# Eight-core decoder step on four working cores: the odd core of each pair works, not the even one

**Trace summary.** One profiled execution on the slowest core, in us unless ns is written; L12 is line 12 of the kernel. 1 busy time (PEld: TensorE's weight loads), 2 busy tenths in 40 slices (PEclk: granted clock), 3 DMA queues, 4 the chain that ended last, 5 costly groups with the idle time before them and its releaser, 6 DMA issues.

```text
span 583.4 us, 12083 instructions; the slowest of 8 cores (6.8 to 583.4 us)
## 1 busy us (share of the span) xinstructions
PE 537.8 (92%) x5751; PEld 201.7 (35%) x5751; DVE 50.2 (9%) x96; ACT 48.9 (8%) x125; POOL 15.0 (3%) x27
## 2 busy tenths in 40 slices
PE   4699999999999699699999999999999999975995
PEld 3263355656322232122333333344443333311221
DVE  1030015212000400010010010010101000000002
ACT  3110015100100410010000010010100100000001
POOL 3000300000000000000000000000000000000000
PEclk9799999999999799899999999999999999998899
DMA  7999999899989888689999999999999999986501
GB/s 289 415 420 346 391 410 392 298 315 353 336 316 335 319 271 333 225 324 398 416 418 422 420 420 384 326 315 379 406 420 421 421 421 412 407 268 215 217 28 61
DMA packets 29616, 199.51 MB, mean 342 GB/s; under 512 B 3515, under 2 KB 3725, under 8 KB 8960
## 3 DMA queue, kind: packets, MB, share of 16 engines
q1 hardware_dynamic: 28368, 195.57, 87.0%
q0 software_dynamic: 1056, 2.96, 1.4%
q10 hardware_dynamic: 144, 0.22, 0.1%
HBM read 197.24 MB, written 1.50 MB: 341 GB/s over the span
## 4 chain that ended last, share of the span: by engine, by line
PE 73%; DMA 24%; DVE 1%; ACT 1%; SPq 1%; issue 0%; DVEq 0%
PE ps L570 64%; DMA ring<-in_weights 24%; PE ps L565 5%; PE ps L491 2%; DVE hp L861 0%; DVE hpg L864 0%; PE ps L665 0%; PE ps L649 0%; PE ps L654 0%; ACT h_op L481 0%; PE ps L628 0%; SPq L266 0%; DVE y_sb L882 0%; DVE zg L761 0%; ACT junk L374 0%
## 5 line engine op out<-in xcount | busy, mean ns | idle before, releaser
L570 PE MATMUL ps<-ring,xf 128*32 128x512 f32 (+1 forms) x2304 | 232.5, 565 | 7.4 <-DMA ring<-in_weights 6.6
L570 PEld LDWEIGHTS ps<-ring,xf 128*32 128x32 f32 x2304 | 74.7, 111 | 162.8 <-issue 145.8
L570 PE MATMUL ps<-ring,h_op 128*32 128x512 f32 x1056 | 119.0, 610 | 10.8 <-DMA ring<-in_weights 10.8
L570 PE MATMUL ps<-ring,xt 128*32 128x256 f32 x1536 | 89.4, 389 | 6.3 <-DMA ring<-in_weights 6.3
L570 PEld LDWEIGHTS ps<-ring,h_op 128*32 128x32 f32 x1056 | 34.0, 112 | 94.6 <-issue 73.2
L570 PEld LDWEIGHTS ps<-ring,xt 128*32 128x32 f32 x1536 | 49.5, 112 | 42.0 <-DMA ring<-in_weights 7.2
L570 PE MATMUL ps<-ring,mix 128*32 128x512 f32 x384 | 42.0, 593 | 1.1 <-DMA ring<-in_weights 1.1
L565 PE MATMUL ps<-ring,xt 128*32 128x512 f32 x224 | 27.8, 594 | 0.0
L570 PEld LDWEIGHTS ps<-ring,mix 128*32 128x32 f32 x384 | 12.0, 110 | 29.8 <-issue 22.2
L761 DVE TENSOR_TENSOR zg<-ps,gain 128x512 f32<-128x512 f32 x6 | 4.0, 687 | 166.3 <-PE ps L570 166.2
L374 ACT ACTIVATE junk<-ps 128x512 f32<-128x512 f32 x6 | 3.6, 597 | 160.0 <-PE ps L570 157.8
(11 more groups left out here) (127 smaller groups left out, 118.3 us busy)
## 6 DMA issues: line engine op xcount, KB each, us to landing
ring<-in_weights SPq DMA_DIRECT2D x160, 1024.0 KB, 28.4
ring<-in_narrow SPq DMA_DIRECT2D x32, 768.0 KB, 13.8
x_q<-in_x_in SPq DMA_DIRECT2D x1, 1024.0 KB, 13.9
x_q<-in_x_in SPq DMA_DIRECT2D x1, 768.0 KB, 5.3
gain<-in_gains POOLq DMA_DIRECT2D x1, 768.0 KB, 14.1
bias<-bias_rows POOLq DMA_DIRECT2D x2, 384.0 KB, 9.4
out_y_q<-y_sb SPq DMA_DIRECT2D x3, 256.0 KB, 2.1
kc<-in_cache_k POOLq DMA_DIRECT2D x1, 256.0 KB, 7.3
```

The source lines that it names most:

```text
L570: mm = nc.tensor.matmul(acc(s_, g)[GN * j:GN * j + GN], operand(s_, g, k), ring[:, c % RING, at:at + n], start=opens, stop=k == last, skip ...
```

**Starting point.**

- time, median of 3 runs: 580.86 us (577.2, 580.86, 585.29)
- span of the profiled execution, slowest core (core 4): 583.4 us
- its PE busy: 537.8 us, 92%
- its DVE, ACT, POOL busy: 50.2, 48.9, 15.0 us
- HBM read, mean: 197.24 MB, 341 GB/s
- ring of weights: chain of waits, PE L570 and DMA: 64% and 24%
- span of cores 0, 2, 4, 6: 562.4, 564.5, 583.4, 571.2 us

**Computes.**

```python
xn = rms_norm(hp, norm_pre_mix[l])
q, k, v, gb, gc, hc = split_proj(xn @ w_in[l])
a = swa_prompt(q, k, v, attn_sinks[l], bias_band, mask_band)
u = gc * hc
c = gb * causal_conv(u_ext, conv_w[l], L)
mix = jnp.concatenate([a, c], axis=-1) @ w_out[l]
hp = hp + rms_norm(mix, norm_post_mix[l])
hp = hp + rms_norm(swiglu(rms_norm(hp, norm_pre_ffn[l]), w_gate[l], w_up[l], w_down[l]),
                   norm_post_ffn[l])
```

**Modification.** The test in `working` compares the core's number modulo 2 with 1 in place of 0, and the outputs are taken from cores 1, 3, 5 and 7. The list of inputs by core and the instructions inside `working` stay the same.

```diff
+WORKING = 1
...
         def working(engine):
 
-            return engine.If(engine.partition_id() % STEP == 0) if STEP > 1 else nullcontext()
+            return engine.If(engine.partition_id() % STEP == WORKING) if STEP > 1 else nullcontext()
...
-    got = [{name: x[f"out_{name}"] for name in outputs} for x in r.results[::STEP]]
+    got = [{name: x[f"out_{name}"] for name in outputs} for x in r.results[WORKING::STEP]]
```

**After the run.** Change in run time: -4.3%.

The kernel after took 558.05 us, median of 4 runs (557.12 to 558.39), against 582.72 us of before, median of 4 (577.2 to 585.29). The ratio is 0.9574, with a 95% interval of 0.9503 to 0.9646: faster by 4.3%. Before took between 567 and 590 us over all its runs of this study.

What follows compares the result with a forecast made beforehand. The prediction took TensorE, fed by weights, to bound the kernel. It added 0 us for TensorE work and transfers to the earlier 580.9 us, forecasting about 580 us, range 565 to 594 us.

Steps and rivals of the forecast that it cites:

- TensorE bounds the kernel: Whole kernel: TensorE sets the time, and its feed of weights decides how far a core falls behind.
- The gap of 21.0 us between core 4 and core 0: Before the change, on equal data: core 0 took 562.4 us and core 4 583.4 us, put down to interrupted feed.
- two stretches with a fallen feed: Core 4 against core 0: 277 against 349 GB/s at 200 to 250 us; 322 against 471 matmuls at 500 to 550 us.
- The 241 matmuls behind: Core 4's shortfall over both stretches, at 0.106 us each: 25.6 us, the whole gap and a little more.
- The expected terms on the path: Working core's path: no instruction or byte removed, so 0 us of TensorE work and 0 us of transfers.
- The time is the worst of four: Across four workers: a draw without an interruption gives about 565 us, the usual draw 580.9 us.
- The mirror case: Odd cores' feed: fewer interruptions there would give 565 us; faster by over 2% had chance 0.17.

**Why the prediction was wrong.**

The main cause: in the kernel before, the odd core of each pair had nothing to do and ended after 7 to 8 us, and some time behind that end one of the 16 lanes that bring the even core's weights ran at half pace, on the slowest core for some 60 us twice in the run. A transfer lands in 16 parts, and TensorE has to wait for the last, which came up to 35.1 us behind the other fifteen. Once that is more than the ring's lead, the time that a landed chunk lies ready before it is used, TensorE stands still. Work on the odd core was hardly disturbed when the even one had ended (2.9 us at most on three of the four odd cores after the change, 13.2 us on the fourth). With the work left on the even cores and the odd ones kept at VectorE multiplications to the end, the kernel took 558.22 us, against 558.05 us after the change; with the workers on cores 0, 3, 4 and 7 of one execution, core 4 took 580.6 us and core 7 555.8 us.

- **"TensorE bounds the kernel, and its feed of weights decides how far a core falls behind."** Right. With three quarters of every second wide chunk left out of the transfers the even cores took 554.7 and 554.8 us, the pace of the odd ones. Between the slowest cores of the two traces the waits for weights (19.5 us) and TensorE's longer busy time (8.2 us, some 6.3 us of it the lower clock) make up the 27.4 us.
- **The gap of 21.0 us between core 4 and core 0 lies in two stretches with a fallen feed, at idle time and a lower clock.** Right as far as it went: waits for weights fell from 24.8 us to 5.3 us and PE busy by 8.2 us. But the feed didn't fall as a whole, and in the later stretch, from 500 to 550 us, the row that the prediction read has 269 GB/s on core 4 against 253 GB/s on core 0: what fell there was the matmuls, 322 against 471. The mean rate was 410 GB/s from 484 to 500 us, while the loss was being built up, and a low rate, 241 GB/s from 516 to 532 us and the 277 GB/s from 200 to 250 us that the prediction took as the disturbance, came only once the ring's lead was used up and the fifteen quick lanes had no free slot to fill. The 241 matmuls behind, priced at 25.6 us, agree with the gap of 21.0 us only roughly.
- **"The expected terms on the path are therefore 0 us of TensorE work and 0 us of transfers."** This is the step that failed. It rested on the idle partner being out of the way once it had ended after 7.8 us, and on both cores of a pair being alike. In its place the runs showed a late sixteenth part on the even cores, which goes when the odd core works or is kept busy. It is worth 583.4 - 556.0 = 27.4 us between the slowest cores of the two traces. A partner that ended at 200.6 us put the first late part at 270 us, one that ended at 7 us at 80 us, and one that ran to the end at none.
- **The time is the worst of four, and the interruptions are drawn by chance, much the same on either core.** Wrong as to the odd cores. Of ten odd workers traced with an ended even partner only one showed a sixteenth part more than 4 us late, at most 13.2 us (core 1 after the change), and it cost nothing: 555.6 us. Of seventeen even workers traced with an ended odd partner fifteen did. That the four even cores lay 21 us apart while the program was the same for all was a sign of a cause outside the program, and it was read as noise that stays.
- **The mirror case, fewer interruptions on the odd cores, gives 565 us.** Right in kind, and taken as a side case at 0.17. The size was off too: core 0's 562.4 us was used as the undisturbed time, while core 0 had a sixteenth part 22.6 us late in it, at 445 us, where undisturbed cores have only 17 to 22 us of lead. Undisturbed is 555 to 556 us. The range began at 565 us and missed the 558.05 us.

The Trainium skill, "DMA: Bandwidth & Descriptors", section "iDMA fabric — 4 AXI ports for 8 engines, asymmetric across TPBs", describes a like asymmetry, measured on trn2: a load stream on the even core of a pair drops from 408.7 to about 290 GB/s beside full-rate HBM reads by GpSimd's own DMA engines, whichever core issues them, and one on the odd core keeps its 408.7. The traces agree with the side that suffers (core 4 at 580.6 us, core 7 at 555.8 us in one execution); that the traffic is of that kind no run here shows. The same section says, within what it calls an unconfirmed explanation, that a bulk load runs at the pace of its slowest engine. The traces agree (fifteen parts at 110.9 us, the last at 139.4 us), though only one lane was slow here.

What stays open: what uses the lane. The worker's own trace has no packet more in it, 29616 in both kernels. It wasn't tried either whether the partner has to have ended or only to be without work while its program still runs, and it isn't known why the late part began 59 to 97 us behind the partner's end on eleven of the even workers traced, 375 to 499 us behind it on four (all of them core 0), and on two not at all (both of them core 2).

**What to carry to other kernels.**

When only some cores of a chip work, which core of a pair works, and what the other does meanwhile, are choices that cost no instruction and can be worth several per cent in a kernel fed by one steady stream of transfers. Read the sixteen landings of a transfer one by one before you believe a mean rate: a single slow lane hid here in a rate 3% low and showed up as a stall 30 us later. Ask too how much lead the ring has at each place of the run, which its number of slots alone doesn't tell. Where equal cores with equal programs differ by more than 1%, take the fastest core as what the program costs and look for the rest outside it.

**What the runs showed of the hardware.**

- An even core's weight transfers were disturbed once its odd partner had ended: one of 16 parts fell up to 35.1 us behind the other fifteen. With a partner running to the end it was never over 2.2 us, on five workers traced.
- During such a stretch 8192-byte packets of one lane took some 470 to 820 ns in place of 312 ns, and the others kept theirs. On the slowest core it lasted some 60 us, twice (77 to 139 us and 484 to 547 us).
- A ring of 13 chunks hid a lag of 25.4 us at 242 us of the span wholly (556.8 us), but not one of 22.6 us at 445 us (562.4 us) or of 35.1 us at 550 us (583.4 us). On an undisturbed core the lead was 25 to 39 us up to 366 us and 17 to 22 us from 380 to 494 us. Four slots less cost the even core 0 10 us and the odd cores nothing.
- A VectorE that multiplied 128x16384 elements in SBUF for 548 us on the partner core cost the worker beside it nothing: 555.4 us.
